# Half B's gathered steps spaced more closely beside A's second mixer; ScalarE activates the dots at the ends of chunks

### Which function is being tuned?

```python
def peer(h, w_query, sub_keys, expert_u, expert_v):
    ...
        gate = jax.nn.softmax(best_s, axis=-1)
        u = expert_u[idx]
        v = expert_v[idx]
        act = jax.nn.gelu(jnp.einsum('td,thkd->thk', xb, u).astype(jnp.float32), approximate=False)
        return jnp.einsum('thk,thkd->td', (gate * act).astype(xb.dtype), v)
```

```python
        proj = h @ w_in[l]
        ...
        y_a = rwkv7_mix(p_rwkv, ...)
        y_b = ssd_mix(p_ssd, ...)
        ...
        merged = g_a * (y_a @ w_up_rwkv[l]) + g_b * (y_b @ w_up_ssd[l])
        x = x + merged @ w_out[l]
```

### Which lines change?

The credit that a step costs is 1.8 up to the end of half A's steps, as before, and 1.45 after them (`LATE_PACE`). At the end of each RWKV chunk the program notes which tiles' dots are complete by then (`close_dots`), lets their sums be put in from there on, and ScalarE issues their Gelu at the end of its own part of that chunk (`open_sums`). The steps, their order and the ring are the same.

```diff
-PACE = 1.8
-PE_PACE = 0.75
+PACE, LATE_PACE, PE_PACE = 1.8, 1.45, 0.75
...
-        self.n, self.activated, self.time, self.n_pe, self.pe_now = 0, 0, 0.0, 0, False
+        self.n, self.activated, self.time, self.n_pe, self.pe_now, self.pace = 0, 0, 0.0, 0, False, PACE
+        self.closed = []
...
+    def activation(self, act, i):
+
+        self.freed(act, self.dotted(i))
+        act.activation(self.coef[:, i % HT, :], self.dots[:, i % HT, :], ACT.Gelu).then_inc(self.act_made, 1)
+
     def activate(self, act):
 
         while self.activated < TT and self.n > self.dotted(self.activated):
-            i = self.activated
-            self.freed(act, self.dotted(i))
-            act.activation(self.coef[:, i % HT, :], self.dots[:, i % HT, :], ACT.Gelu).then_inc(self.act_made, 1)
+            self.activation(act, self.activated)
             self.activated += 1
+
+    def close_dots(self, c):
+
+        while self.activated < TT and self.n > self.dotted(self.activated):
+            self.closed.append((c, self.activated))
+            self.activated += 1
+
+    def open_sums(self, act, c):
+
+        for at, i in self.closed:
+            if at == c:
+                self.activation(act, i)
...
-        while self.time >= PACE:
+        while self.time >= self.pace:
...
-            self.time -= PE_PACE if self.on_pe(*self.plan[self.n][0:2]) else PACE
+            self.time -= PE_PACE if self.on_pe(*self.plan[self.n][0:2]) else self.pace
...
                 def _(pe):
                     self.sum_up(pe)
+        self.pace = LATE_PACE
         if not kept:
...
                     beside(m, dve, 8.0)
+                    if m.side:
+                        m.side.close_dots(c)
                     dve.wait_ge(tail_made, 4 * c + 4)
...
                     pass_on(q0 + 2 * R_LEVELS + 1)
+                    if m.side:
+                        m.side.open_sums(act, c)
```

### What does the profiler show before the change?

One profiled execution on the slowest core, in us unless ns is written; L12 is line 12 of the kernel. 1 busy time (PEld: TensorE's weight loads), 2 busy tenths in 40 slices (PEclk: granted clock), 3 DMA queues, 4 the chain that ended last, 5 costly groups with the idle time before them and its releaser, 6 DMA issues. The chain is left out here.

```text
span 4003.6 us, 44680 instructions
## 1 busy us (share of the span) xinstructions
PE 2671.4 (67%) x17677; PEld 1952.8 (49%) x17677; DVE 2233.9 (56%) x4113; ACT 531.7 (13%) x1037; POOL 1309.2 (33%) x1088
## 2 busy tenths in 40 slices
PE   2768356779910067799947550398999778587774
PEld 2567245564400055688835440276888556332231
DVE  5342698768689967788759689624222553200001
ACT  0130002100000012222211000032222210000001
POOL 0000045457777755566635467200000000100000
PEclk6788678889955577899967775698999789699997
DMA  8222188679999988799876889532333222799996
GB/s 316 74 74 84 37 280 303 232 270 368 364 386 388 374 312 286 241 345 348 306 245 196 314 315 372 208 93 71 102 101 84 83 95 76 317 425 428 428 428 286
DMA packets 445584, 1006.32 MB, mean 251 GB/s; under 512 B 30397, under 2 KB 291911, under 8 KB 431047
## 3 DMA queue, kind: packets, MB, share of 16 engines
q0 software_dynamic: 151200, 549.54, 37.2%
q1 hardware_dynamic: 263524, 419.24, 29.0%
q10 hardware_dynamic: 30659, 34.80, 2.5%
HBM read 972.01 MB, written 31.47 MB: 251 GB/s over the span
## 5 line engine op out<-in xcount | busy, mean ns | idle before, releaser
L1234 POOL DMA_INDIRECT ring<-in_peer_u_dram,index x512 | 667.0, 1303 | 796.3 <-POOLq L190 361.7
L1234 POOL DMA_INDIRECT ring<-in_peer_v_dram,index x512 | 605.3, 1182 | 338.6 <-DVE h_rows_b L1300 138.7
L334 PE MATMUL bank<-hT,weights 128*128 128x256 f32 x2240 | 512.6, 394 | 162.7 <-DMA weights<-in_w_in_dram 73.0
L334 PEld LDWEIGHTS bank<-hT,weights 128*128 128x128 f32 x2240 | 443.7, 199 | 231.8 <-issue 94.2
L1482 PE MATMUL bank<-hT,weights 128*128 128x256 f32 x1792 | 420.6, 390 | 47.2 <-DVEq L149 22.6
L1482 PEld LDWEIGHTS bank<-hT,weights 128*128 128x128 f32 x1792 | 337.1, 193 | 97.2 <-issue 48.9
L1300 DVE SCALAR_TENSOR_TENSOR h_rows_b<-ring,coef,h_rows_b 128x1024 f32<-128x1024 f32 x254 | 325.7, 1282 | 31.5 <-SPq L132 6.4
L1294 DVE SCALAR_TENSOR_TENSOR ring<-ring,h_rows_a 128x1024 f32<-128x1024 f32 x256 | 308.7, 1224 | 56.0 <-DMA ring<-in_peer_u_dram,index 51.6
L1294 DVE SCALAR_TENSOR_TENSOR ring<-ring,h_rows_b 128x1024 f32<-128x1024 f32 x256 | 298.2, 1221 | 9.7 <-SPq L132 9.7
L2661 PE MATMUL bank<-xp_ring,weights 128*64 128x512 f32 x1024 | 254.1, 654 | 69.5 <-DMA xp_ring<-in_w_exp_gate_dram 48.9
L2445 POOL MEMSET weights<- 128x1024 f32 x1 | 1.0, 957 | 868.6 <-POOLq L160 868.6
(11 more groups left out here) (500 smaller groups left out, 4009.6 us busy)
## 6 DMA issues: line engine op xcount, KB each, us to landing
xp_ring<-in_w_exp_gate_dram SPq DMA_DIRECT2D x16, 4096.0 KB, 35.6
xp_ring<-in_w_exp_up_dram SPq DMA_DIRECT2D x16, 4096.0 KB, 33.3
xp_ring<-in_w_exp_down_dram SPq DMA_DIRECT2D x16, 4096.0 KB, 33.8
weights<-in_w_in_dram SPq DMA_DIRECT2D x112, 512.0 KB, 4.2
weights<-in_w_in_dram SPq DMA_DIRECT2D x54, 1024.0 KB, 11.3
ada_rows<-in_w_ada_dram SPq DMA_DIRECT2D x16, 1536.0 KB, 10.6
weights<-in_w_out_dram SPq DMA_DIRECT2D x16, 1024.0 KB, 5.2
weights<-in_peer_w_query_dram SPq DMA_DIRECT2D x16, 1024.0 KB, 5.8
```

Source lines behind the costliest of these rows:

```text
L334: ins = pe.matmul(m.ps[b][:, 0:TH], m.weights[:, s, k, c * P:(c + 1) * P], rhs(k), start=(k == 0), stop=(k == k_tiles - 1))
L1234: pool.indirect_dma_start(out=self.ring[:, n % RING, :], out_offset=None, in_=self.tables[table], in_offset=bass.IndirectOffsetOnAxis(ap=s ...
```

### What were the times without the change?

| | before |
|---|---|
| median of three runs | 4008.97 us |
| the profiled execution's own time | 4005.37 us |
| span of the profile | 4003.6 us |
| PE / DVE / POOL busy | 67% / 56% / 33% |
| DMA over the span | 251 GB/s |
| A's second mixer with B's steps beside it | about 1403 to 2366 us |
| B's steps that are left, alone | about 2366 to 2552 us |

### What happened to the run time?

Faster: a run takes 1.2% less time than it did.

| | before | after |
|---|---|---|
| median, us | 4010.21 (4008.68 to 4033.02, 4 runs) | 3967.20 (3960.08 to 3968.89, 4 runs) |
| profiled execution's own time, us | 4005.37 | 3968.89 |
| span of the profile, us | 4003.6 | 3967.1 |

The ratio is 0.9876, 95% interval 0.9839 to 0.9914: 43 us faster by the medians.

A forecast was written before the change was run, and what follows sets the result against it. Half B's mixer waits for B's steps, 131 of them running alone. Moving 92 saves 130 us, 60 us come back in the stages that take them, 70 gained: 3939 us, between 3900 and 3982.

The forecast's parts named there:

- The main cause: Half B's steps alone, before its mixer: 131 run there, and each one moved out saves about 1.41 us.
- How many steps move: Out of the stretch of steps alone: 92 fewer, about 39 left, worth 130 us.
- The earlier Gelu as what lets sums follow dots in the chunks: Dots end late in the third chunk; tile 2's weights are ready, so some 63 sums follow at once without stall.
- What comes back: Time the moved steps add before the chunks, in them and in SSD and merge: together 60 us.
- The chunks: 43 steps more mostly fit, but products wait behind longer runs and DMA rises to about 383 GB/s: 22 us.
- The projection: Before the chunks, 20 steps more cost about 15 us; the projection has VectorE room but little on the DMA side.
- SSD with merge: 30 steps of 1.28 us are 38 us there, with VectorE already busy; 23 us taken as exposed.
- The strongest way to the other side: Gathers limit the whole mixer, all 92 steps exposed at 1.71 us: some 28 us slower, 4037 us; slower by over 1%: 0.04.

The follow-up runs named there:

- thin gathers: Half B's gathers fetch 128 x 1 KB, read four times by VectorE; applied to the kernel before, 3966.65 us, and to the changed kernel, 3919.99 us.
- short steps: VectorE works a quarter of the columns in half B's steps, whole rows gathered; applied to the kernel before, 3942.29 us, and to the changed kernel, 3902.65 us.

### Why was the prediction right, and one size in it too small?

**The main cause.** A step is one gather of rows with its dot product or weighted addition on VectorE. Half B's steps that ran with nothing beside them fell from 131 to 37, and this stretch from 187.3 to 56.4 us: 130.9 us off the path that sets the end, since half B's own mixer waits for the last step. The 94 steps went beside half A's second mixer, whose stages got 78.6 us longer in turn (norms 0.9, projection 15.0, preparation 3.1, RWKV chunks 33.1, SSD with merge 26.5). Net 52.3 us in these stages of the two profiles, 43 us by the medians.

**How many steps move** was forecast as 92, from the credits, and 130 us for them; 94 and 130.9 us were measured. That each is worth about 1.4 us alone held: 130.9 / 94 = 1.39.

**The earlier Gelu as what lets sums follow dots in the chunks** held, and weighs more than the prediction said outright. With steps at the closer pace of 1.45 but without the Gelu at the ends of chunks the kernel took 4032.1 us, 1.0051 times the kernel before (interval 1.0028 to 1.0074): 64 steps more than in the changed kernel stood alone, which takes 89.2 us (145.6 against 56.4), while the chunks were only 26.1 us shorter (396.1 against 422.2). Against the kernel before, the pace then costs 16.9 us in the projection, 27.9 in SSD with merge and 59.2 in all five stages, and gets 41.7 us back from the steps alone. The earlier Gelu with the old pace was not run; the credit of the chunks would buy one step more there at most.

**What comes back** was the term that was mis-sized: 60 us forecast, 78.6 measured.

- The chunks: 22 us forecast for 43 steps more, 33.1 measured for 44. The forecast named products that wait behind longer runs of steps, and a higher DMA rate (383 GB/s forecast, 342 measured), but no loss of clock. More than half of the 33.1 us was not waiting at all: TensorE's busy time for the same matmuls rose by 17.6 us, from 361.3 to 378.9, with the granted clock falling from 0.98 to 0.94 of 2.4 GHz (a loss of 2% of 389 us and 6% of 422 us, 17.5 us apart). After one new wait of 3.5 us it stood at 1.2 GHz for 24 us. The Trainium skill, "TensorE: Matmul & The Clock Gate", Part 1, describes the clock as released by activity and throttled without it; the 0.50 behind that wait and the 1.00 ahead of it agree. The new waits themselves were 12.0 us for VectorE's products of the recurrence and 7.0 us for weights. Two limits lie next to each other there. With gathers of a quarter of the bytes and VectorE's work kept, the chunks still grew by 38.5 us, 14.6 of them TensorE's waits for VectorE's products. With VectorE's work in the steps cut to a quarter and the bytes kept, they still grew by 35.1 us, and TensorE's wait for weights rose from 12.8 to 37.6 us; but there the gathers also came denser than in the real kernels, so this shows that the DMA limit lies near, not how much it cost.
- The projection: of 15 us forecast for norms, projection and preparation together, 19.0 were measured, 15.0 of them in the projection, for 14 steps, 1.07 us each. The DMA rate stood at some 395 GB/s before and after, the median time until the weights landed went from 18.1 to 28.3 us, and 10.4 of the 15.0 us are TensorE's waits for them. With the gathers of a quarter of the bytes the projection grew by 1.5 us only. With the old pace of 1.8 put back in the projection alone, it fell by 16.3 us for 13 steps (1.25 each), the steps alone rose by 17.0, and the kernel took 0.9862 of the time before, against 0.9876 with the whole change: a step there costs nearly what it costs alone.
- SSD with merge: 23 us forecast, 26.5 measured, for 29 steps. TensorE's wait for one VectorE product of the SSD rose from 29.7 to 43.0 us, half of it. With the thin gathers the stage grew by 32.7, so VectorE's order alone is enough; with the short steps by 21.3, and what set that remainder was not separated.

**The strongest way to the other side**, every moved step exposed at GpSimd's 1.71 us, did not come: over the mixer 94 steps cost 78.6 us, 0.84 each, and in the chunks 0.75 (33.1 / 44). GpSimd was busy 293 of 422 us in the chunks. It had named the direction in which the forecast erred, but not the engine.

**Left open.** Up to the end of half A's steps, the profiled run after was 14.3 us later than the one before (1415.6 against 1401.3 us), on the same work. In the other traces with the old pace this point lay at 1406.2 and 1411.7 us, in the others with the closer pace at 1410.8, 1416.0, 1407.3 and 1417.9. The two groups overlap, with means 7 us apart, and eleven runs of the kernel before on one chip lay between 3997 and 4024 us; how much of the 14.3 us is scatter between executions and whether a part belongs to the change was not settled. With 1.5 us behind half B's steps it makes the difference between 52.3 us by stages and 36.5 us between the two profiled spans.

### What carries over to other kernels?

Work moved from a stretch where it runs alone into one where it runs beside something else is worth its time alone less what it costs there, and that cost is read from the stage that takes it: a stage whose DMA rate is already level (395 GB/s here) took gathers at nearly their full price (1.07 to 1.25 of 1.39 us), though VectorE was busy only 75 of 110 us there in the kernel before. Where two engines or queues are both near their limit, taking one away need not lower the cost; take each away in turn, and look whether doing so loads the other more. Count the clock too: small new waits of TensorE made its own matmuls slower. And when a pace is raised, look for the next dependence in the order (here the Gelu between dots and sums): the closer pace ran into it and lost 0.5%, and with it removed gained 1.2%.

### What was not expected of the hardware?

GpSimd's time for one gather in the chunks depended on what VectorE did and not on the bytes: 1411 ns in the kernel before, with VectorE working 1024 columns a step, 1426 ns with a quarter of the bytes, and 958 ns with VectorE working 256 columns. Before with thin gathers, then before with short steps (the plain one is in the earlier trace rows):

```profile
L1237 POOL DMA_INDIRECT ring<-in_peer_u_dram,index x160 | 228.1, 1426 | 135.4 <-DVE ring L1301 92.4 <-issue 43.0
```

```profile
L1234 POOL DMA_INDIRECT ring<-in_peer_u_dram,index x160 | 153.3, 958 | 225.7 <-DVE ring L1296 192.2 <-issue 33.5
```

The Trainium skill, "GPSIMD Engine Reference", section "1. Specifications", says that GpSimd shares its SBUF interfaces with VectorE and meets contention where a VectorE instruction has two SBUF inputs, as each dot product and each weighted addition here has. The rows of the chunks go that way, but the steps alone do not fit: there a gather took only 1105 ns, with VectorE busy with such instructions for 167 of 186 us, a larger share than in the chunks. So that this contention is the cause is not shown, and what set the gather's time stays open.

Short steps also made the chunks of the kernel before longer, 403.7 us against 389.1: with VectorE out of the way the gathers came in denser bursts, and TensorE waited 12.8 us for weights where it had waited for none.
